# Moving norm tails behind later matmuls and loading layer-1 adaLN weights earlier in a two-layer trunk

## Chip, cores and metric

The kernel runs on the 8 cores of one Trainium2 chip, each core with one prompt of 2048 tokens and 16 running sequences of 8 tokens (128 tokens). The cores exchange nothing. The time is that of the slowest core in device microseconds.

A core has five engines, each with its own instruction stream, which it works through strictly in order: PE (TensorE, matrix multiply into PSUM banks), ACT (ScalarE), DVE (VectorE), POOL (GpSimd) and SP (SyncE). Here POOL and SP mostly issue DMA transfers. Engines wait for each other by semaphores.

## What is computed

Two layers, each a mixer and a channel MLP, every sub-layer behind an RMSNorm with shift, scale and gate from a conditioning vector (adaLN). Cut from the reference:

```python
def trunk(x, c, ...):
    for i in range(2):
        sh1, sc1, g1, sh2, sc2, g2 = split(silu(c) @ w_ada[i] + b_ada[i], 6)
        h = rms_norm(x, norm_g[i, 0]) * (1 + sc1) + sh1
        if i == 0: y = pool_mixer(h)     # trailing means of 2, 4, 8, 16 tokens, minus the token, per-group matmul
        else:      y = sgu_mixer(h)      # gelu(h W_in) = u, v; v = layer_norm(v); (u * (tril(W_s) v + b)) W_out
        x = x + g1 * y
        h = rms_norm(x, norm_g[i, 1]) * (1 + sc2) + sh2
        x = x + g2 * (relu(h @ w1[i]) ** 2 @ w2[i])
    return rms_norm(x, final_g), ...     # and the new pooling buffers and v rows
```

D_MODEL is 1024, D_FF 4096, w_ada is 1024 x 6144 per layer.

## The kernel before

Everything is held transposed: channels on the 128 partitions in 8 chunks (`dc`), tokens along the free axis, the residual `xT` in f32 and the normed `hT` in bf16, both in SBUF for the whole run. Tokens are in five groups: 0 to 3 are the prompt's 512 columns each, group 4 is the 128 sample columns.

**Order.** There is no planner. `S.add` appends an instruction to its engine's list and works out the waits from the regions that it reads and writes, so the order in which the Python code calls it is the order on each engine.

**Weights.** A ring of six SBUF slots of 1 MB (`ring`, NS = 6) takes the weights as "pieces" in the order of the list `pieces`. POOL issues them (line 272), converting f32 to bf16 on the way. Piece i goes to slot i mod 6, and `issue_ready` issues strictly in list order: a piece is issued when `done_piece` has been called for the one six places earlier. Before, the order is 12 adaLN pieces of layer 0, the pooling weights, then for each of MLP 0's eight blocks a w1 piece, a w2 piece and, for blocks 0 to 5, two adaLN pieces of layer 1; then the SGU's and MLP 1's weights.

**`ada_piece`** (line 286) multiplies one adaLN piece: 32 small matmuls into the bank psM (line 293) and 4 evacuations on ACT (line 300). `ada_derive_*` then makes scale and gate factors on DVE.

**`norm_group`** (line 345) is the norm of one token group, in five steps: 8 squares on ACT (line 352, three buffers `sq`); 8 matmuls with a matrix of ones on PE, which sum them (line 355, bank psS); one DVE operation (line 360); Ln and Exp on ACT (lines 363, 365); then the modulation. For a prompt group that is per chunk one operation on DVE (385) and one on ACT (388), for the sample group three small operations on DVE (396, 399, 413), 24 in all, with a scratch `tmp` at the end of `scr`.

**Stages.** `pool_mixer` (layer 0's mixer) goes over the five groups: DVE makes the differences, PE multiplies (577), DVE adds the residual (428). After group g, `pm_after` does the second norm for group g - 1, and after group 4 for groups 3 and 4. `mlp` goes over 40 steps (8 blocks of the hidden dimension x 5 groups): `mm1` is 32 matmuls into psA (455), each of its four banks evacuated on ACT by a ReLU (461) and a square (463); `mm2` is 32 matmuls into psB (480), with the residual on DVE (428; for group 4, 434 and 437). On PE they are staggered: mm1 of step i, then mm2 of step i - 1. There are three banks of each kind. In the last block, each group's next norm is issued one step behind. `sgu` goes over nine tiles (eight of 256 prompt columns, one of 128 sample columns): v matmuls (638), Gelu and sums on ACT (644, 648), the layer norm on DVE (654 to 674, over one shared buffer `vst`), u matmuls (685), the spatial matmuls (700, 703), the output matmuls (714) and the residual (721; for the sample tile 726, 729). Its norms for the second MLP are issued one tile behind: groups 0 to 2 after tiles 2, 4 and 6, groups 3 and 4 after the last tile. The layer norm's gain and bias are loaded into `scr` by SP at the SGU's start (617, 618), the bias at the address where the sample norm has its `tmp`.

## Time and profile before

| | us |
|---|---|
| median of 3 runs | 1791.82 (1786.07 to 1839.74) |
| the profiled execution's own time | 1790.67 |
| its span on the slowest core (core 5) | 1789.1 |
| the other cores' spans | 1782.7 to 1788.8 |
| PE busy | 1398.7 |
| DVE busy | 873.3 |
| ACT busy | 659.6 |

How to read the rows further down: PE, DVE, ACT, POOL, SP are the engines (PEld is the loading of PE's weights). A row of the timeline has start, duration, engine, source line, operation, output <- inputs, shapes and the count of instructions that were merged, then in brackets the idle time before it and what ended it. Matmul ends are modelled, so neighbouring matmul rows can overlap by a fraction of a microsecond, and some matmul records are missing. The chain is the sequence of work that ended last, followed back from the end.

### The profile page before, as it was taken

The numbers are of one execution on the slowest core, as the hardware profiler recorded it, in microseconds if no ns is written. First come the engines' busy times: TensorE is split into PE (matmuls) and PEld (weight loads), VectorE is DVE, ScalarE is ACT, GpSimd is POOL, SyncE is SP. The second block draws the span as 40 slices with busy tenths as digits, with TensorE's granted clock in tenths as the row PEclk, the third lists the DMA queues.
The fourth block names the chain that finished last, engine by engine and source line by source line (L and its number), as shares of the span: only waits on it lengthen the run. The fifth ranks groups of instructions, "written<-read, shape, count | busy, mean of one in ns | idle before, by whom it ended". The sixth has DMA issues, their size and how long they took to land.

```text
span 1789.1 us, 23796 instructions; the slowest of 8 cores (1782.7 to 1789.1 us)
## 1 busy us (share of the span) xinstructions
PE 1398.7 (78%) x7898; PEld 696.6 (39%) x7898; DVE 873.3 (49%) x1683; ACT 659.6 (37%) x1333; POOL 64.5 (4%) x86
## 2 busy tenths in 40 slices
PE   0232327999999999985698898877999999999962
PEld 0110103444444444432355444453444444444421
DVE  0158775344443444455544454445444544544466
ACT  0460335333333333356424342435333333333332
POOL 1010000000000000000000000010000000000000
PEclk9855657999999999997788776887999999999985
DMA  9999001256355256402100000019113222300022
GB/s 216 181 155 117 0 0 27 25 71 80 40 71 85 34 74 92 55 5 35 25 1 1 1 1 1 1 24 142 25 24 48 28 29 40 48 1 1 1 95 106
DMA packets 74040, 89.63 MB, mean 50 GB/s; under 512 B 4401, under 2 KB 56881, under 8 KB 73906
## 3 DMA queue, kind: packets, MB, share of 16 engines
q0 software_dynamic: 58400, 66.30, 28.0%
q1 hardware_dynamic: 15522, 21.81, 4.0%
q8 instruction: 67, 1.10, 0.2%
q14 instruction: 51, 0.42, 0.1%
HBM read 143.84 MB, written 11.01 MB: 87 GB/s over the span
## 4 chain that ended last, share of the span: by engine, by line
PE 65%; DVE 17%; ACT 7%; issue 6%; DMA 3%; another core or an unknown queue 1%; DVEq 1%; POOL 1%; ACTq 0%; POOLq 0%; SPq 0%
PE psA L455 26%; PE psB L480 26%; PE psB L714 4%; PE psS L355 3%; DMA ring<-w_ada 3%; ACT hT_sb L388 2%; DVE hT_sb L385 2%; DVE scr L434 1%; DVE xT_sb L375 1%; DVE scr L539 1%; DVE xT_sb L437 1%; DVE scr L672 1%; ACT sq L352 1%; PE psA L638 1%; DVE scr L670 1%
## 5 line engine op out<-in xcount | busy, mean ns | idle before, releaser
L428 DVE SCALAR_TENSOR_TENSOR xT_sb<-psB,der,xT_sb 128x512 f32<-128x512 f32 x544 | 406.1, 750 | 417.7 <-PE psB L480 370.0
L480 PE MATMUL psB<-aT,ring 128*128 128x512 bf16 (+1 forms) x2560 | 510.2, 353 | 57.9 <-DVE scr L434 45.9
L455 PE MATMUL psA<-hT_sb,ring 128*128 128x512 bf16 (+1 forms) x2560 | 495.2, 352 | 13.3 <-ACT aT L461 13.3
L461 ACT ACTIVATE aT<-psA 128x512 bf16<-128x512 f32 (+1 forms) x320 | 169.6, 530 | 572.5 <-PE psA L455 571.5
L480 PEld LDWEIGHTS psB<-aT,ring 128*128 128x128 bf16 x2560 | 234.6, 99 | 320.8 <-issue 86.6
L455 PEld LDWEIGHTS psA<-hT_sb,ring 128*128 128x128 bf16 x2560 | 232.4, 99 | 263.1 <-issue 28.1
L463 ACT ACTIVATE aT<-aT 128x512 bf16<-128x512 bf16 (+1 forms) x320 | 181.0, 566 | 31.7 <-ACT aT L461 3.0
L352 ACT ACTIVATE sq<-xT_sb 128x512 bf16<-128x512 f32 (+1 forms) x200 | 96.8, 553 | 217.1 <-PE psS L355 185.1
L355 PE MATMUL psS<-sq,ones 128*128 128x512 bf16 (+1 forms) x200 | 73.2, 419 | 56.9 <-ACT sq L352 47.4
L577 PE MATMUL psB<-aT,ring 128*128 128x512 bf16 (+1 forms) x80 | 32.0, 537 | 101.3 <-DVE xT_sb L428 43.0
L385 DVE SCALAR_TENSOR_TENSOR hT_sb<-xT_sb,der,rstd 128x512 bf16<-128x512 f32 x128 | 86.2, 745 | 24.4 <-ACT rstd L365 24.4
L293 PE MATMUL psM<-siluT,ring 128*128 128x17 bf16 x768 | 23.6, 173 | 94.2 <-DMA ring<-w_ada 59.8
L685 PE MATMUL psA<-hT_sb,ring 128*128 128x256 bf16 (+1 forms) x432 | 63.1, 310 | 39.7 <-ACT scr L644 39.6
L434 DVE TENSOR_TENSOR scr<-psB,der 128x128 f32<-128x128 f32 x136 | 39.6, 291 | 102.9 <-PE psB L480 90.3
L388 ACT ACTIVATE hT_sb<-hT_sb,modT 128x512 bf16<-128x512 bf16 x128 | 84.6, 719 | 12.3 <-DVE hT_sb L385 12.1
L714 PE MATMUL psB<-aT,ring 128*128 128x256 bf16 (+1 forms) x576 | 81.9, 319 | 0.2 <-DVE rstd L726 0.2
L714 PEld LDWEIGHTS psB<-aT,ring 128*128 128x128 bf16 x576 | 64.1, 117 | 16.6 <-issue 0.3
L644 ACT ACTIVATE scr<-psA 128x512 f32<-128x512 f32 x26 | 15.4, 594 | 146.8 <-PE psA L641 93.5
L685 PEld LDWEIGHTS psA<-hT_sb,ring 128*128 128x128 bf16 x432 | 44.9, 112 | 56.1 <-issue 45.9
L355 PEld LDWEIGHTS psS<-sq,ones 128*128 128x128 bf16 x200 | 20.5, 103 | 108.4 <-issue 103.9
L293 PEld LDWEIGHTS psM<-siluT,ring 128*128 128x128 bf16 x768 | 22.3, 100 | 96.1 <-issue 96.0
L360 DVE TENSOR_SCALAR rstd<-psS 128x512 f32<-128x512 f32 (+1 forms) x25 | 15.3, 611 | 87.9 <-PE psS L355 87.9
(91 smaller groups left out, 789.2 us busy)
## 6 DMA issues: line engine op xcount, KB each, us to landing
ring<-mlp_w POOLq DMA_DIRECT2D x32, 1024.0 KB, 19.0
ring<-w_ada POOLq DMA_DIRECT2D x24, 1024.0 KB, 35.3
xT_sb<-xT SPq DMA_DIRECT2D x4, 2048.0 KB, 36.1
yT<-xT_sb SPq DMA_DIRECT2D x32, 256.0 KB, 2.1
ring<-sgu_w_in POOLq DMA_DIRECT2D x4, 1024.0 KB, 14.4
ring<-sgu_w_out POOLq DMA_DIRECT2D x2, 1024.0 KB, 10.8
hT_sb<-spT POOLq DMA_DIRECT2D x1, 736.0 KB, 79.1
xT_sb<-xT SPq DMA_DIRECT2D x1, 512.0 KB, 41.8
```

The source lines that it names most:

```text
L352: S.add("act", lambda e, si=si, dc=dc, t0=t0, n=n: e.activation(out=sq[si].ap()[:, 0:n], in_=xT.ap()[:, dc, t0:t0 + n], func=AF.Square), r ...
L355: S.add("pe", lambda e, si=si, dc=dc, n=n: e.matmul(psS.ap()[:, 0:n], ones.ap(), sq[si].ap()[:, 0:n], start=(dc == 0), stop=(dc == NDC - 1 ...
L385: S.add("dve", lambda e, hs=hs, xs=xs, R=R, dc=dc: e.scalar_tensor_tensor(out=hs, in0=xs, scalar=der.ap()[:, l, vA, dc, 0:1], in1=R, op0=A ...
L388: S.add("act", lambda e, hs=hs, dc=dc: e.activation(out=hs, in_=hs, func=AF.Identity, bias=modT.ap()[:, l, vsh, dc, 0:1], scale=1.0), read ...
L428: S.add("dve", lambda e: e.scalar_tensor_tensor(out=xs, in0=ps_ap, scalar=der.ap()[:, l, kG, dout_c, 0:1], in1=xs, op0=ALU.mult, op1=ALU.add),
L434: S.add("dve", lambda e: e.tensor_tensor(out=tmp, in0=ps_ap.rearrange("p (b t) -> p b t", t=8), in1=bc_seq(der.ap(), l, kG, dout_c), op=AL ...
L455: S.add("pe", lambda e, pso=pso, wv=wv, dc=dc, fc=fc, c0=c0, n=n: e.matmul(pso, wv[:, dc, fc * 128:(fc + 1) * 128], hT.ap()[:, dc, c0:c0 + n],
L461: S.add("act", lambda e, av=av, pso=pso: e.activation(out=av, in_=pso, func=AF.Relu), reads=[(("psA", bi), 0, 512)], writes=areg)
L463: S.add("act", lambda e, av=av: e.activation(out=av, in_=av, func=AF.Square), reads=areg, writes=areg)
L480: S.add("pe", lambda e, pso=pso, wv=wv, dc=dc, fc=fc, n=n, ab=ab: e.matmul(pso, wv[:, fc, dc * 128:(dc + 1) * 128], aT[ab].ap()[:, fc, 0:n ...
L685: S.add("pe", lambda e, pso=pso, wv=wv, dc=dc, fc=fc, c0=c0, n=n: e.matmul(pso, wv[:, dc, (fc % 4) * 128:(fc % 4 + 1) * 128], hT.ap()[:, d ...
L714: S.add("pe", lambda e, pso=pso, wv=wv, dco=dco, cc=cc, gT=gT: e.matmul(pso, wv[:, cc, (dco % 4) * 128:(dco % 4 + 1) * 128], gT[cc], start ...
```

## The change

1. **Earlier adaLN pieces.** Five of layer 1's twelve adaLN pieces (0 to 4) move in the weight list to directly behind the pooling weights, and `pm_after` multiplies one after each of the five groups of the pooling mixer. The other seven go to MLP 0's blocks 0 to 3 (two, two, two, one), and the derivation moves from block 5 to block 3.
2. **Norms of layer 0, groups 3 and 4** (`norm_group(0, 1, 3)` and `(0, 1, 4)`) are no longer issued at the end of the pooling mixer but as `lazy` calls in MLP 0: group 3's behind mm1 of step 0, group 4's behind mm1 of step 1.
3. **Norm (1, 0, 4)**, the sample group's norm ahead of the SGU, is issued behind the SGU's first tile (`flush=False` returns it as `tail0`).
4. **Norms (1, 1, 3) and (1, 1, 4)** ahead of MLP 1 come back from `sgu` as `tail1`, a list of three calls of which the first (for tile 6) does nothing, and are issued in MLP 1: the empty one behind mm1 of step 0, both norms behind mm1 of step 1.
5. The sample norm's scratch `tmp` moves from `scr` into the unused columns 128 to 256 of its `rstd` buffer.
6. An assertion at build time that a piece is not used before its load was issued.

```diff
-    ADA1_AFTER_BLK = {0: [0, 1], 1: [2, 3], 2: [4, 5], 3: [6, 7], 4: [8, 9], 5: [10, 11]}
+    ADA1_AFTER_BLK = {0: [5, 6], 1: [7, 8], 2: [9, 10], 3: [11]}
...
     pieces.append(("pool", 0, 0, d_wpool.ap().rearrange("g (cc p) j -> p (g cc) j", p=128), (8, 256)))
+    for a in range(5):
+        pieces.append(("ada", 1, a) + colpiece(d_wada.ap()[1], a * 512))
...
-                    tmp = scr.ap()[:, 3968:4096].rearrange("p (b t) -> p b t", t=8)
-                    treg = [SCR(15872, 16384)]
+                    tmp = rstd[ri].ap()[:, 128:256].rearrange("p (b t) -> p b t", t=8)
+                    treg = [(("rstd", ri), 0, 512)]
...
-    def mlp(l, after_blk=None, after_last=None):
+    def mlp(l, after_blk=None, after_last=None, lazy=(), flush=True):
...
         for i in range(len(steps) + 1):
             if i < len(steps):
                 mm1(i)
+                if lazy and i < 2:
+                    lazy.pop(0)()
+                    while i == 1 and lazy:
+                        lazy.pop(0)()
             if i >= 1:
                 mm2(i - 1)
-        while pending:
-            after_last(pending.pop(0))
+        rest_ = [(lambda g=g: after_last(g)) for g in pending]
+        if flush:
+            for f_ in rest_:
+                f_()
+            return []
+        return rest_
...
+            if lazy:
+                lazy.pop(0)()
             if after_sub is not None:
                 if si >= 1:
-                    after_sub(si - 1)
+                    if si - 1 >= 6:
+                        tail.append(lambda j=si - 1: after_sub(j))
+                    else:
+                        after_sub(si - 1)
                 if si == len(subs) - 1:
-                    after_sub(si)
+                    tail.append(lambda j=si: after_sub(j))
+        return tail
...
     def pm_after(g):
-        if g >= 1:
+        if 1 <= g <= 3:
             norm_group(0, 1, g - 1)
-        if g == 4:
-            norm_group(0, 1, 4)
+        if ada1:
+            ada_piece(1, ada1.pop(0))
...
-    mlp(0, after_blk=mlp0_after_blk, after_last=lambda g: norm_group(1, 0, g))
+    tail0 = mlp(0, after_blk=mlp0_after_blk, after_last=lambda g: norm_group(1, 0, g),
+                lazy=[lambda: norm_group(0, 1, 3), lambda: norm_group(0, 1, 4)], flush=False)
...
-    sgu(after_sub=sgu_after)
+    tail1 = sgu(after_sub=sgu_after, lazy=tail0)
...
-    mlp(1, after_last=final_group)
+    mlp(1, after_last=final_group, lazy=tail1)
```

What this does to the engines' rows, at three places. Line numbers of the changed kernel are a little higher (275 for 272, 358 for 355, 459 for 455, 465 for 461, 484 for 480).

POOL's DMA issues from the pooling weights (`w_pool`) on, before:

```order
L272 DMA ring0<-w_pool 128x8x256
L272 DMA ring1<-mlp_w1 128x8x512
L272 DMA ring2<-mlp_w2 128x4x1024
L272 DMA ring3<-w_ada 128x8x512
L272 DMA ring4<-w_ada 128x8x512
L272 DMA ring5<-mlp_w1 128x8x512
L272 DMA ring0<-mlp_w2 128x4x1024
```

And after, the same place:

```order
L275 DMA ring0<-w_pool 128x8x256
L275 DMA ring1<-w_ada 128x8x512
L275 DMA ring2<-w_ada 128x8x512
L275 DMA ring3<-w_ada 128x8x512
L275 DMA ring4<-w_ada 128x8x512
L275 DMA ring5<-w_ada 128x8x512
L275 DMA ring0<-mlp_w1 128x8x512
L275 DMA ring1<-mlp_w2 128x4x1024
```

MLP 0's first w1 piece moved from slot 1, free early, to slot 0, which the pooling weights hold until the last pooling matmul.

PE at the hand-over from the pooling mixer to MLP 0 (577 and 589 are the pooling matmuls of group 4), before:

```order
L577 MATMUL psB<-aT,ring 128x128 x16
L355 MATMUL psS<-sq,ones 128x512 x8
L355 MATMUL psS<-sq,ones 128x128 x8
L455 MATMUL psA<-hT_sb,ring 128x512 x64
L480 MATMUL psB<-aT,ring 128x512 x32
```

After:

```order
L589 MATMUL psB<-aT,ring 128x128 x16
L296 MATMUL psM<-siluT,ring 128x17 x32
L459 MATMUL psA<-hT_sb,ring 128x512 x32
L358 MATMUL psS<-sq,ones 128x512 x8
L459 MATMUL psA<-hT_sb,ring 128x512 x32
L358 MATMUL psS<-sq,ones 128x128 x8
L484 MATMUL psB<-aT,ring 128x512 x32
```

The statistics of groups 3 and 4 moved behind the first and second mm1. ACT's row moves likewise, here after the change (465 and 467 are the evacuations of step 0's mm1, 355 the squares, 391 the modulation of group 3; before, the squares and the modulation of both groups stood ahead of all evacuations):

```order
L465 ACTIVATE aT<-psA 128x512
L467 ACTIVATE aT<-aT 128x512
L355 ACTIVATE sq<-xT_sb 128x512 x8
L366 ACTIVATE rstd<-rstd 128x512
L368 ACTIVATE rstd<-rstd 128x512
L391 ACTIVATE hT_sb<-hT_sb,modT 128x512 x8
L465 ACTIVATE aT<-psA 128x512
L467 ACTIVATE aT<-aT 128x512
```

On DVE nothing trades places here: the sample group's 24 operations stood and stand directly ahead of the residuals of step 0's mm2.

PE at the hand-over from the SGU to MLP 1 (714 and 728 are the output matmuls of the last tile), before:

```order
L714 MATMUL psB<-aT,ring 128x128 x64
L355 MATMUL psS<-sq,ones 128x512 x8
L355 MATMUL psS<-sq,ones 128x128 x8
L455 MATMUL psA<-hT_sb,ring 128x512 x64
L480 MATMUL psB<-aT,ring 128x512 x32
```

After:

```order
L728 MATMUL psB<-aT,ring 128x128 x64
L459 MATMUL psA<-hT_sb,ring 128x512 x64
L358 MATMUL psS<-sq,ones 128x512 x8
L358 MATMUL psS<-sq,ones 128x128 x8
L484 MATMUL psB<-aT,ring 128x512 x32
```

Both statistics moved behind the two mm1, directly ahead of the first mm2.

## Rows read from the trace of the kernel before

**Rows 1.** The page: PE's to POOL's busy time, and the chain by engine.

```profile
PE 1398.7 (78%) x7898; PEld 696.6 (39%) x7898; DVE 873.3 (49%) x1683; ACT 659.6 (37%) x1333; POOL 64.5 (4%) x86
PE 65%; DVE 17%; ACT 7%; issue 6%; DMA 3%; another core or an unknown queue 1%; DVEq 1%; POOL 1%; ACTq 0%; POOLq 0%; SPq 0%
```

**Rows 2.** Timeline, pooling to MLP 0 (start, duration, engine, line, operation, idle before).

```profile
272.44 0.75 POOL L272 DMA_DIRECT2D ring<-mlp_w  x1 [143.16 <-PE psS L355]
284.32 0.69 ACT L352 ACTIVATE sq<-xT_sb 128x128 bf16<-128x128 f32 x3
287.10 16.00 PE L455 MATMUL psA<-hT_sb,ring 128*128 128x512 bf16 x64
287.34 0.29 DVE L360 TENSOR_SCALAR rstd<-psS 128x128 f32<-128x128 f32 x1 [3.74 <-PE psS L355]
...
296.29 0.60 ACT L461 ACTIVATE aT<-psA 128x512 bf16<-128x512 f32 x1 [0.41 <-PE psA L455]
297.25 0.29 DVE L413 TENSOR_TENSOR hT_sb<-scr,modT 128x128 bf16<-128x128 f32 x1
```

**Rows 3.** The chain in order of time (start, duration): both MLPs' second mm1 pair.

```profile
310.00 6.91 PE psA L455 x32
...
1254.87 6.91 PE psA L455 x32
```

**Rows 4.** Timeline, MLP 0 to SGU, and the SGU's second tile.

```profile
851.33 5.36 ACT L388 ACTIVATE hT_sb<-hT_sb,modT 128x512 bf16<-128x512 bf16 x8 [1.30 <-DVE hT_sb L385]
...
875.06 0.69 DVE L674 CAST scr<-scr 128x1024 bf16<-128x1024 f32 x1
...
899.78 1.89 PE L638 MATMUL psA<-ring,hT_sb 128*128 128x512 bf16 x8
...
902.13 0.60 ACT L644 ACTIVATE scr<-psA 128x512 f32<-128x512 f32 x1 [17.03 <-PE psA L641]
...
911.24 0.69 DVE L674 CAST scr<-scr 128x1024 bf16<-128x1024 f32 x1
```

**Rows 5.** Timeline, SGU to MLP 1.

```profile
1201.41 0.92 POOL L272 DMA_DIRECT2D ring<-mlp_w  x1
...
1214.91 0.61 PE L714 MATMUL psB<-aT,ring 128*128 128x128 bf16 x8 [0.19 <-DVE rstd L726]
...
1220.01 1.28 ACT L363 ACT_TABLE_LOAD   x1 [1.47 <-DVE rstd L360]
...
1223.60 5.36 ACT L388 ACTIVATE hT_sb<-hT_sb,modT 128x512 bf16<-128x512 bf16 x8 [0.95 <-DVE hT_sb L385]
...
1231.36 16.61 PE L455 MATMUL psA<-hT_sb,ring 128*128 128x512 bf16 x64
```

**Rows 6.** Timeline, PE in MLP 0's block 0: adaLN pieces, then mm2.

```profile
339.25 0.96 PE L293 MATMUL psM<-siluT,ring 128*128 128x17 bf16 x32
...
342.17 8.75 PE L480 MATMUL psB<-aT,ring 128*128 128x512 bf16 x32
```

**Rows 7.** Busy time by engine in one group of the pooling mixer.

```profile
core 5: us, PE busy (x) PEld busy (x) DVE busy (x) ACT busy (x) POOL busy (x), PEclk, DMA share, GB/s
197.00:228.00 31.00, 9.99 (x24) 2.79 (x25) 24.15 (x45) 11.03 (x19) 0.00 (x0) 0.61 0.00 0
```

**Rows 8.** DMA issues at 362 to 363.2 and 1200 to 1202: us to landing.

```profile
ring<-w_ada POOLq DMA_DIRECT2D x1, 1024.0 KB, 11.9
...
ring<-mlp_w POOLq DMA_DIRECT2D x1, 1024.0 KB, 15.3
```

**Rows 9.** Timeline, a norm inside MLP 0's last block: squares, mm1, evacuation, mm2.

```profile
781.35 2.71 ACT L352 ACTIVATE sq<-xT_sb 128x512 bf16<-128x512 f32 x5 [4.25 <-PE psS L355]
...
784.41 5.34 PE L455 MATMUL psA<-hT_sb,ring 128*128 128x512 bf16 x24
...
794.11 3.57 PE L455 MATMUL psA<-hT_sb,ring 128*128 128x512 bf16 x8 [4.35 <-ACT aT L461]
...
797.47 8.23 PE L480 MATMUL psB<-aT,ring 128*128 128x512 bf16 x32
```

More of the change, by code:

```diff
@@ L255, in pview @@
     def pview(i):
+        assert i < state["issued"], "ring piece %d consumed before its DMA was issued" % i
         a, b = pieces[i][4]
@@ L439, in add_residual @@
                   reads=xr + treg, writes=xr)
-    def mlp(l, after_blk=None, after_last=None):
+    def mlp(l, after_blk=None, after_last=None, lazy=(), flush=True):
         steps = [(blk, g) for blk in range(8) for g in range(5)]
         pending = []
+        lazy = list(lazy)
         def mm1(si):
@@ L609, in sgu_setup, with sgu @@
         S.add("pool", lambda e: e.dma_start(out=binv.ap(), in_=d_binv.ap()), writes=[("binv", 0, 1)], stream="s_binv")
-    def sgu(after_sub=None):
+    def sgu(after_sub=None, lazy=()):
         l = 1
+        lazy = list(lazy)
+        tail = []
         banks4 = [(psA[0], ("psA", 0)), (psA[1], ("psA", 1)), (psA[2], ("psA", 2)), (psM, "psM")]
@@ L771, in build_program @@
               reads=[SCR(dc * 512, (dc + 1) * 512)], stream="o_nps1")
+    ada1 = list(range(5))
     def pm_after(g):
-        if g >= 1:
+        if 1 <= g <= 3:
             norm_group(0, 1, g - 1)
-        if g == 4:
-            norm_group(0, 1, 4)
+        if ada1:
+            ada_piece(1, ada1.pop(0))
     pool_mixer(after_group=pm_after)
@@ L782, in mlp0_after_blk @@
             ada_piece(1, a_)
-        if blk == 5:
+        if blk == 3:
             ada_derive_A(1, 0)
```

## The prediction

> **What bounds the kernel now.** I read the page first: TensorE (PE) is busy for 78% of the span, and the chain of work that ended last runs on PE for 65% of it, almost all in the two channel MLPs [rows 1]. In the middle of an MLP there is nothing to win by moving other engines' work, and whatever matmuls are added there or taken out count in full. So I looked for stretches where PE stands still, in the timeline around the three places where one stage hands over to the next. At each of them PE waits for the norm tails, the RMSNorm of the last prompt group (group 3, 512 columns) and of the sample group (group 4, 128 columns):
>
> - pooling to MLP 0: the ring slot of the pooling weights comes free at 272.44, the MLP's first matmul starts at 287.10, and its first three runs of 32 matmuls (mm1 of steps 0 and 1, mm2 of step 0; below run one, two, three) are over at 310.00 [rows 2, 3];
> - MLP 0 to the gating mixer (SGU): ACT ends group 3's modulation at 851.33 + 5.36 = 856.7, group 4 follows, and DVE ends the first normalised tile at 875.06 + 0.69 = 875.8 [rows 4];
> - SGU to MLP 1: the last SGU matmuls end at 1215.5, the MLP starts at 1231.36, and the same three runs are over at 1254.87 [rows 3, 5].
>
> The engines work strictly in the order in which the program issues, so what matters is what stands behind what in each engine's row. The change swaps places there; it takes away no work but one load.
>
> **Part 1: five adaLN pieces leave MLP 0.** A pair of such pieces stands between two PE steps from 339.25 to 342.17, 2.9 us [rows 6]; a lone one is one stretch of 0.96. Before, six blocks carry a pair; after, three carry a pair and one a lone piece. PE gains 3 x 2.92 - 0.96 = 7.8 us. In the pooling stage the five are free: in the 31 us of one group DVE works for 24 and sets the pace, PE for 10 and ACT for 11 [rows 7]; each piece adds some 2 us to PE at half clock and four small evacuations to ACT. Without that cover they would cost the 7.8 us again. The derivations on DVE two blocks earlier are as hidden as before.
>
> **Part 2: the price of the earlier weights.** Since five ring slots now hold adaLN pieces, MLP 0's first weight piece gets the slot of the pooling weights. Before, it was loaded during the pooling stage and lay ready; after, it is issued when the last pooling matmul is done, at 272.44 as the piece that takes this slot now [rows 2]. The first of a burst of three landed 11.9 us after its issue, the first of a burst of four or more 15.3 [rows 8]. I take 12, since nothing else moves data at that time: MLP 0 starts at 284.4 (bounds 284.3 and 287.8). So the norm tails that are moved away here win 2.7 us, not 15.
>
> **Part 3: the tails inside MLP 0's first runs.** Call the start T. Run one takes 9.0 us as before, because PE starts at half clock: ACT's evacuation of its fourth bank starts at 296.29, 9.2 after 287.10 [rows 2]. Then PE's next instructions are group 3's eight statistics matmuls. Each needs a square by ACT, and in ACT's row the eight squares stand behind the four evacuations of run one. The last of these ends at T + 10.5, eight squares take 8 x 0.54 = 4.4 [rows 9], and PE gets to run two at T + 15.2. In run two PE fills three banks and needs ACT for the fourth, but ACT first does group 3's modulation. Exactly this order exists already in MLP 0's last block, and there such a run took from 784.41 to 797.47, 13.1 us where 6.9 are usual [rows 3, 9]. That gives T + 28.3. Next are group 4's statistics, again behind run two's evacuations on ACT: 1.5 for the last one, then 2.8 as from 284.32 to 287.10 [rows 2], T + 32.6. PE now starts run three, whose residuals on DVE stand behind group 4's tail of 24 small operations. These took from 287.34 to 297.54 [rows 2], and hid under runs one and two; now they begin with run three. PE fills three banks and waits; the first residual (0.75) ends at T + 32.9 + 10.2 + 0.9 = T + 44, and the other five banks take 4.3 at full clock or 8.9 at half (8 matmuls took 3.57 after a wait [rows 9]); I take 6.5. Run three ends at T + 50.5 = 334.9, against 310.0: 25 us lost, with the 2.7 already in it. The bounds are 22 (the five banks at full clock) and 31 (half clock, the late landing).
>
> **Part 4: the gating mixer's start.** Only group 4's tail is deferred here, to behind the first of the SGU's nine tiles, and its scratch no longer shares an address with the layer norm's bias. The first Gelu can start when ACT has ended group 3 and loaded a table (1.28 [rows 5]), at 858.0. In an undisturbed tile the same chain from Gelu to DVE's last cast takes 902.13 to 911.93, 9.8 [rows 4]; so it ends at 867.8, 8.0 earlier. Behind tile one the tail comes back. On PE 2.2 us of statistics (the 2.8 from 284.32 to 287.10, less the first squares, which are ready by then): tile two's matmuls start at 899.78 - 8.0 + 2.2 = 894.0. On DVE the tail of 10.2 [rows 2], longer by a load of the Ln table (1.28): it ends at 905.7, and only then comes tile two's layer norm, 6 of the 9.8 (the rest is Gelu and squares on ACT, which do not wait for DVE). Tile two's cast ends at 911.7, against 911.93. The 8 us are given back in full: 0, with bounds of -8 (the tail hidden after all) and +3.
>
> The Trainium skill ("ScalarE: Activation LUTs", What ACT_TABLE_LOAD costs) prices a switch of tables at 2.66 us, the load and a drain; the load's row agrees with its 1.28, and no run here shows the drain by itself. By the page the sum would be up to 1.4 us higher.
>
> **Part 5: MLP 1's start.** Of the deferred list the first entry is empty, so both tails stand between run two and run three. The first weights are issued at 1201.41 and land after 15.3 [rows 5, 8]: MLP 1 starts at 1216.7 instead of 1231.36. Runs one and two take 13.8 (2 x 6.91) at full clock, or 16.5 as before after a long idle [rows 5]; PE comes straight from work, so I take 13.8 and they end at 1230.5. From there: 1.5 for evacuations, 4.9 for squares and statistics, 0.7 for DVE's first operation, 9.0 from the end of that to the end of the modulation (the table load's start at 1220.01 to 1228.96 [rows 5]), 2.5 for group 4's statistics: run three starts 18.6 later, at 1249.1. Then the same tail of DVE as in part 3, 18 us, to 1267.2 against 1254.87: 12.5 us lost, bounds 9 and 18.
>
> **Sum.** 1790.7 (the profiled execution's own time, 1.1 under the median of the runs shown) - 7.8 + 25 + 0 + 12.5 = 1820, 1.6% slower.
>
> **Rivals.**
>
> *Tails covered (not slower).* At both MLP starts ACT and DVE finish the tails while PE does runs one and two. Then run three starts at 284.4 + 16.0 = 300.4 instead of 303.1, and at 1230.5 instead of 1248.0: 1790.7 - 7.8 - 2.7 - 17.5 = 1763. It is decided by how long PE waits for group 3's and group 4's statistics: under 2 us each for this. Against it: the squares stand behind the evacuations in ACT's row, and the last block of MLP 0 shows what that costs [rows 9].
>
> *Cold after every wait (slower by over 2%).* After a wait of 4.35 us PE ran at half speed, 8 matmuls in 3.57 after 24 in 5.34 [rows 9]. If MLP 1's first runs, both third runs and what follows one of them all start so, 2.7 comes on top at MLP 1's start, 2.4 at each third run and 1.7 behind one: 1829. The page "TensorE: Matmul & The Clock Gate" of the Trainium skill (Why this matters for your kernels) has the rule that idle gaps between bursts put the engine back to its low clock, which speaks against a schedule that makes new gaps; the row after the wait of 4.35 us agrees.
>
> *Late weights (slower by over 2%).* The first piece of MLP 0 shares the DMA engines with the next one issued right behind it, so that both land after twice 11.9: 12 us more, 1832. For it: the 15.3. Against it: the 11.9, with two pieces behind it.
>
> *SGU keeps its lead.* Tile two does not wait for DVE: 1812. Against it: DVE's strict order.
>
> **How the numbers follow.** My forecast 0.62; cold 0.15; late weights 0.11; lead kept 0.08; tails covered 0.04. Without the last, and with the bounds of parts 3 to 5 not all met at once, the range is 1808 to 1834. Within 2% of 1792 (about what a measurement of this kernel can tell from no change) lies 1756 to 1828. Half of the cold and late cases fall beyond it, and a tenth or so of the forecast's own: slower 0.26, within 0.71, faster 0.03.
>
> **What would show it.** After: PE waiting for a DMA of the first weights for about 10 us before MLP 0; in run two of MLP 0 a wait for ACT; before run three of both MLPs a wait for ACT's squares, in MLP 1 of some 16 us, and inside it a wait of 6 us or more for DVE's residual; SGU's second tile starting its wide DVE operations late by 6 us; blocks 3 to 5 of MLP 0 shorter by 2 to 3 us. If PE's waits at the third runs are short, parts 3 and 5 are wrong; if blocks do not get shorter, part 1 is.

## The result, and the profile after

The changed kernel takes 1817.52 us (median; 1791.89 for the kernel before): a ratio of 1.0139, 95% interval 1.0109 to 1.017, or 25 us slower. The forecast was 1820 (1808 to 1834), "within 2%". The profiled execution took 1814.76, its span 1813.2 on core 4. In some executions of these kernels cores of one die ran at a lower granted clock and took up to 12% longer; the ratios leave these executions out, where they are too many for a median the lowest time is named, and squares_w1_fold, whose profile holds two such cores (2 and 3), is read by medians and by core 0.

The page after, answering [rows 1]: PE does the same 7898 matmuls, and less of the chain lies on it.

```profile
PE 1390.0 (77%) x7898; PEld 693.6 (38%) x7898; DVE 872.8 (48%) x1683; ACT 661.0 (36%) x1335; POOL 64.5 (4%) x86
PE 63%; DVE 17%; ACT 7%; issue 6%; DMA 3%; another core or an unknown queue 1%; DVEq 1%; POOL 1%; ACTq 0%; POOLq 0%
```

To place the 25 us I read five marks in the timeline of each core and took the median over the eight: **A** from the DMA issue that takes the pooling weights' slot to the end of run three of MLP 0 (read as the start of PE's next row); **B** from there to the first POOL operation of the SGU's layer norm (the end of the statistics of tile one's first half); **C** from there to the same place in tile two; **D** from the SGU's last matmul to the end of run three of MLP 1; **E** from there to the end. The SGU's tiles between C and D (some 305) are not in the table. The other rows are the experiments further down.

| us | A | B | C | D | E | time |
|---|---|---|---|---|---|---|
| before | 37.4 | 560.8 | 36.3 | 37.6 | 534.3 | 1791.89 |
| after | 64.3 | 540.2 | 44.0 | 50.7 | 532.7 | 1817.52 |
| ada_only | 40.1 | 553.8 | 36.3 | 39.1 | 534.3 | 1787.20 |
| mlp0_tail_first | 40.1 | 544.9 | 44.0 | 50.7 | 532.6 | 1796.71 (lowest) |
| mlp1_tail_first | 63.6 | 535.3 | 43.8 | 37.6 | 534.8 | 1803.59 |
| sgu_tail_first | 64.4 | 548.0 | 36.3 | 50.5 | 532.7 | 1818.95 |
| dve_tail_behind_mm2 | 54.5 | 541.3 | 44.0 | 40.6 | 536.0 | 1799.41 |
| w1_early | 48.5 | 560.9 | 43.8 | 50.4 | 532.2 | 1818.26 |
| w1_behind_ada | 48.3 | 540.8 | 43.9 | 50.4 | 532.2 | 1796.06 (lowest) |
| squares_first | 23.4 | 570.5 | 36.3 | 23.4 | 535.5 | 1774.04 |
| squares_first_last | 24.9 | 551.6 | 35.4 | 23.4 | 530.6 | 1750.19 |
| squares_w1 | 24.9 | 534.7 | 34.9 | 23.5 | 530.6 | 1728.96 (lowest) |
| squares_w1_fold | 24.9 | 538.3 | 34.8 | 23.7 | 510.2 | 1714.27 |

From before to after: +26.9 in A, -20.6 in B, +7.7 in C, +13.1 in D, -1.6 in E, together +25.5; the part between C and D is 1.0 longer.

Timeline of after from the pooling mixer to MLP 0, answering [rows 2] (start, duration, engine, line, operation, count, idle time before and what ended it):

```profile
273.43 1.62 POOL L275 DMA_DIRECT2D ring<-mlp_w  x2 [142.85 <-PE psB L589]
275.03 1.78 POOL L275 DMA_DIRECT2D ring<-w_ada  x2
276.77 1.67 POOL L275 DMA_DIRECT2D ring<-mlp_w  x2
287.64 9.26 PE L459 MATMUL psA<-hT_sb,ring 128*128 128x512 bf16 x32 [13.89 <-DMA ring<-mlp_w]
298.27 4.25 ACT L355 ACTIVATE sq<-xT_sb 128x512 bf16<-128x512 f32 x8
302.88 5.34 PE L459 MATMUL psA<-hT_sb,ring 128*128 128x512 bf16 x24
306.25 5.36 ACT L391 ACTIVATE hT_sb<-hT_sb,modT 128x512 bf16<-128x512 bf16 x8 [0.96 <-DVE hT_sb L388]
311.51 0.58 ACT L465 ACTIVATE aT<-psA 128x512 bf16<-128x512 f32 x1
312.23 3.26 PE L459 MATMUL psA<-hT_sb,ring 128*128 128x512 bf16 x8 [4.01 <-ACT aT L465]
319.23 4.44 PE L484 MATMUL psB<-aT,ring 128*128 128x512 bf16 x12
329.94 2.06 DVE L431 SCALAR_TENSOR_TENSOR xT_sb<-psB,der,xT_sb 128x512 f32<-128x512 f32 x3
330.83 7.25 PE L484 MATMUL psB<-aT,ring 128*128 128x512 bf16 x20 [7.17 <-DVE xT_sb L431]
```

The chain of after in order of time, answering [rows 3]: the second mm1 pair of each MLP begins at

```profile
338.08 6.91 PE psA L459 x32
...
1280.63 6.91 PE psA L459 x32
```

instead of 310.00 and 1254.87. Every wait forecast for A has its row: the first weights (13.89), squares behind evacuations (an evacuation is ACT's copy of a PSUM bank; ACT reaches the squares at 298.27, the end of the fourth one), an evacuation behind group 3's modulation (4.01), a residual behind the sample group's 24 operations (7.17).

Timeline of after from the SGU to MLP 1, answering [rows 5]:

```profile
1229.61 13.98 PE L459 MATMUL psA<-hT_sb,ring 128*128 128x512 bf16 x64
1244.91 4.25 ACT L355 ACTIVATE sq<-xT_sb 128x512 bf16<-128x512 f32 x8
1245.67 4.22 PE L358 MATMUL psS<-sq,ones 128*128 128x512 bf16 x8 [2.08 <-ACT sq L355]
1250.84 1.28 ACT L366 ACT_TABLE_LOAD   x1 [1.68 <-DVE rstd L363]
1260.24 0.55 PE L358 MATMUL psS<-sq,ones 128*128 128x128 bf16 x3 [10.36 <-ACT sq L355]
1262.22 4.06 PE L484 MATMUL psB<-aT,ring 128*128 128x512 bf16 x12
1272.96 2.06 DVE L431 SCALAR_TENSOR_TENSOR xT_sb<-psB,der,xT_sb 128x512 f32<-128x512 f32 x3
1273.85 6.79 PE L484 MATMUL psB<-aT,ring 128*128 128x512 bf16 x20 [7.57 <-DVE xT_sb L431]
```

PE starts 0.2 us before the last SGU row ends (rows' ends are modelled), and the two runs take 14.0 at full clock (granted 1.00). Then the whole tail, statistics of group 3, modulation on DVE and ACT, squares of group 4, stands between run two and run three: 18.6 us from 1243.6 to 1262.22.

Timeline of after from MLP 0 to the SGU's second tile, answering [rows 4]:

```profile
868.93 5.36 ACT L391 ACTIVATE hT_sb<-hT_sb,modT 128x512 bf16<-128x512 bf16 x8 [0.95 <-DVE hT_sb L388]
874.31 1.28 ACT L658 ACT_TABLE_LOAD   x1
884.22 0.69 DVE L688 CAST scr<-scr 128x1024 bf16<-128x1024 f32 x1
...
910.91 1.28 ACT L366 ACT_TABLE_LOAD   x1 [0.84 <-DVE rstd L363]
912.21 0.31 ACT L366 ACTIVATE rstd<-rstd 128x128 f32<-128x128 f32 x1
...
912.94 1.28 ACT L658 ACT_TABLE_LOAD   x1
...
922.34 0.15 DVE L668 TENSOR_TENSOR lnst<-lnst 128x1 f32<-128x1 f32 x1
...
928.10 0.69 DVE L688 CAST scr<-scr 128x1024 bf16<-128x1024 f32 x1
```

From the end of group 3's modulation (874.29) to the end of the first cast (884.91) it takes 10.6 us, where it was 19.1 (856.7 to 875.8 in [rows 4]). But tile two's layer norm starts at 922.34, right behind the sample group's last operation, and the distance between the tiles grows by 7.7.

### The profile page after: what moved, and what is told of

Its sections match the earlier page's. It is cut to its first block, busy times and chain, and to the rows that moved or that the text cites. A ratio compares the mean times of both kernels' runs of the same rounds, so it can differ in the third digit from the quotient of the medians.

```text
span 1813.2 us, 23770 instructions; the slowest of 8 cores (1803.1 to 1813.2 us)
## 1 busy us (share of the span) xinstructions
PE 1390.0 (77%) x7898; PEld 693.6 (38%) x7898; DVE 872.8 (48%) x1683; ACT 661.0 (36%) x1335; POOL 64.5 (4%) x86
## 4 chain that ended last, share of the span: by engine, by line
PE 63%; DVE 17%; ACT 7%; issue 6%; DMA 3%; another core or an unknown queue 1%; DVEq 1%; POOL 1%; ACTq 0%; POOLq 0%
PE psB L484 25%; PE psA L459 25%; PE psB L728 4%; DMA ring<-w_ada 3%; PE psS L358 2%; ACT hT_sb L391 2%; DVE hT_sb L388 2%; DVE scr L437 1%; DVE xT_sb L378 1%; DVE scr L551 1%; DVE scr L686 1%; ACT sq L355 1%; DVE scr L684 1%; DVE xT_sb L440 1%; PE psA L652 1%
## 5 line engine op out<-in xcount | busy, mean ns | idle before, releaser
L484 PE MATMUL psB<-aT,ring 128*128 128x512 bf16 (+1 forms) x2560 | 516.3, 356 | 73.2 <-DVE scr L437 45.9
L459 PE MATMUL psA<-hT_sb,ring 128*128 128x512 bf16 (+1 forms) x2560 | 492.9, 351 | 30.6 <-ACT aT L465 16.7
L589 PE MATMUL psB<-aT,ring 128*128 128x512 bf16 (+1 forms) x80 | 31.9, 536 | 97.5 <-DVE xT_sb L431 43.0
L699 PE MATMUL psA<-hT_sb,ring 128*128 128x256 bf16 (+1 forms) x432 | 61.1, 302 | 55.0 <-ACT scr L658 54.5
L388 DVE SCALAR_TENSOR_TENSOR hT_sb<-xT_sb,der,rstd 128x512 bf16<-128x512 f32 x128 | 86.2, 746 | 23.7 <-ACT rstd L368 23.7
L296 PE MATMUL psM<-siluT,ring 128*128 128x17 bf16 x768 | 23.7, 174 | 91.6 <-DMA ring<-w_ada 75.6
L391 ACT ACTIVATE hT_sb<-hT_sb,modT 128x512 bf16<-128x512 bf16 x128 | 84.6, 719 | 11.4 <-DVE hT_sb L388 11.4
L363 DVE TENSOR_SCALAR rstd<-psS 128x512 f32<-128x512 f32 (+1 forms) x25 | 15.3, 611 | 134.1 <-PE psS L358 134.1
L303 ACT ACTIVATE modT<-psM,vecs_sb 128x17 f32<-128x17 f32 x96 | 18.2, 271 | 112.4 <-PE psM L296 112.4
## 6 DMA issues: line engine op xcount, KB each, us to landing
xT_sb<-xT SPq DMA_DIRECT2D x4, 2048.0 KB, 36.3
```

What stands on the lines that cost most here:

```text
L388: S.add("dve", lambda e, hs=hs, xs=xs, R=R, dc=dc: e.scalar_tensor_tensor(out=hs, in0=xs, scalar=der.ap()[:, l, vA, dc, 0:1], in1=R, op0=A ...
L391: S.add("act", lambda e, hs=hs, dc=dc: e.activation(out=hs, in_=hs, func=AF.Identity, bias=modT.ap()[:, l, vsh, dc, 0:1], scale=1.0), read ...
L459: S.add("pe", lambda e, pso=pso, wv=wv, dc=dc, fc=fc, c0=c0, n=n: e.matmul(pso, wv[:, dc, fc * 128:(fc + 1) * 128], hT.ap()[:, dc, c0:c0 + n],
L484: S.add("pe", lambda e, pso=pso, wv=wv, dc=dc, fc=fc, n=n, ab=ab: e.matmul(pso, wv[:, fc, dc * 128:(dc + 1) * 128], aT[ab].ap()[:, fc, 0:n ...
L699: S.add("pe", lambda e, pso=pso, wv=wv, dc=dc, fc=fc, c0=c0, n=n: e.matmul(pso, wv[:, dc, (fc % 4) * 128:(fc % 4 + 1) * 128], hT.ap()[:, d ...
```

## Experiments

**Each norm tail put back ahead of its stage, one place at a time.** The first keeps only the adaLN move (and the scratch move), with all tails as before:

```diff
-    tail0 = mlp(0, ..., lazy=[lambda: norm_group(0, 1, 3), lambda: norm_group(0, 1, 4)], flush=False)
+    norm_group(0, 1, 3)
+    norm_group(0, 1, 4)
+    tail0 = mlp(0, ..., flush=False)
...
-    tail1 = sgu(after_sub=sgu_after, lazy=tail0)
+    for f_ in tail0:
+        f_()
+    tail1 = sgu(after_sub=sgu_after)
...
-    mlp(1, after_last=final_group, lazy=tail1)
+    for f_ in tail1:
+        f_()
+    mlp(1, after_last=final_group)
```

> Of the change only the five adaLN pieces in the pooling stage (and the sample norm's new scratch) are kept; all norm tails stand where they stood before. My theory (the tails behind other work are what costs, the moved pieces gain): about 1780, 8 to 14 us under the kernel before, with MLP 0 some 10 us shorter and MLP 0's start no later than before, because the late weights (10.8 to 16.0 us after the slot is free in the changed kernel) land while PE waits for the norm tails anyway (14.7). Rival (late weights cost by themselves): MLP 0 starts several us later than 14.7 after the slot is free and the time is 1785 or more.

Measured: 1787.20, ratio 0.9986 (0.9972 to 0.9999). That is some 2 us under the kernel before, where 8 to 14 were expected. The gain in MLP 0 is there (B: -7.0 of the 7.8), but A got 2.7 longer, D 1.5 (39 instead of 37.6 on five cores; the kernel before has that on three) and the tiles between C and D 1.7. Timeline of ada_only at the start of MLP 0:

```profile
273.45 1.01 PE L296 MATMUL psM<-siluT,ring 128*128 128x17 bf16 x32
275.20 4.27 ACT L355 ACTIVATE sq<-xT_sb 128x512 bf16<-128x512 f32 x8
290.98 9.40 PE L459 MATMUL psA<-hT_sb,ring 128*128 128x512 bf16 x31
```

The fifth piece stands behind the last pooling group, where nothing covers it, and the squares of the norm begin behind its evacuations. PE's wait for the squares is about as long as before (10.8 in all, 9.5 before), only later; no wait for weights is seen, so the rival's reason (late weights) is wrong although its time was met.

The next three are the changed kernel with one of the three edits above each: only the first (mlp0_tail_first), only the third (mlp1_tail_first), only the second (sgu_tail_first).

> The changed kernel with the norms of groups 3 and 4 back ahead of MLP 0. Theory: the 27 us that MLP 0's first three runs lose (from 37.4 to 64.5 after the slot is free) come back, 1789 to 1791. Rival (the late landing of the weights is the loss, not the order): no more than 3 us come back, 1814.

Measured: lowest 1796.71, and 1797.12 for the profiled execution, some 20 us below after; there is no ratio. A falls by 24.2 to 40.1, the very A of ada_only, and B is 4.7 longer. So the deferral in MLP 0 costs the 24 us of A, less than I expected because the baseline now holds the uncovered fifth piece, and gives back the 4.7 of B, which are PE's clock alone (see "The sum" below).

> The changed kernel with both norm tails back ahead of MLP 1. Theory: the stretch from the SGU's last matmul to the end of the third run goes from 50.7 back to 37.6 to 39.2, 1803 to 1805. Rival (tails covered there, and the loss is elsewhere): 1816 or more.

Measured: 1803.59, ratio 1.0058 (1.0035 to 1.0081). D is back at 37.6: MLP 1's start costs 13 us in D, as the forecast had it; E gives 2.1 of it back (534.8 against 532.7), and B is 4.9 shorter by the clock.

> The changed kernel with the sample group's norm back ahead of the SGU. Theory (the 8 us won at the SGU's start are given back at its second tile): first tile 8 us later, second tile's interval 36.3 instead of 44.0, the time within 2 us of the changed kernel, 1815 to 1818. Rival (the lead is kept): 1824.

Measured: 1818.95, ratio 1.0142 (1.0118 to 1.0166), the same as after. C is 36.3 again (7.7 less), B 7.8 longer: what the SGU wins at its start is what it loses at tile two.

**The wait inside run three.** The sample group's modulation goes behind run three's residuals, in both MLPs:

```diff
-    lazy=[..., lambda: norm_group(0, 1, 4)]
+    lazy=[..., lambda: norm_group(0, 1, 4, part="stats")],
+    after_mm2=lambda: norm_group(0, 1, 4, part="mod")
...
                 mm2(i - 1)
+                if i == 1 and after_mm2 is not None:
+                    after_mm2()
```

> The changed kernel with one thing altered in both MLPs: the sample group's modulation (24 DVE operations) is issued behind the residuals of run three instead of ahead of them; the statistics of groups 3 and 4 stay where the change put them. My theory: run three's wait for DVE's residual (7.17 and 7.57 us in the profile after the change) goes, and the 10 us of DVE fit under the next mm1: about 1817.5 - 14.7 = 1803 us (1799 to 1806). Rival: the tail only waits one step further, PE meets it again at the residuals of the second mm2, and the time stays at 1812 to 1818.

Measured: 1799.41, ratio 1.0066 (1.0049 to 1.0082), 18 us less than after. A and D fall by 9.8 and 10.1, more than the waits of 7.2 and 7.6. Timeline of dve_tail_behind_mm2 in MLP 0: run three, then the same place one step on.

```profile
320.01 9.13 PE L484 MATMUL psB<-aT,ring 128*128 128x512 bf16 x31
...
340.11 4.48 PE L484 MATMUL psB<-aT,ring 128*128 128x512 bf16 x20 [1.47 <-DVE xT_sb L431]
```

Run three is one piece now, and the tail meets PE one step later for 1.47 us only, so the rival's mechanism exists at a fifth of its price. What goes beyond the waits is PE's clock, and it is not all kept: E is 3.3 longer than in after, so D and E together win 6.8. In after, run three of MLP 1 was interrupted, and both parts of it ran partly at 1.2 and partly at 2.4 GHz (busy time by stretch; the granted clock is the third number from the end of a row):

```profile
core 4: us, PE busy (x) PEld busy (x) DVE busy (x) ACT busy (x) POOL busy (x), PEclk, DMA share, GB/s
1262.22:1266.30 4.08, 4.06 (x13) 1.38 (x12) 2.33 (x8) 0.62 (x2) 0.00 (x0) 0.67 0.00 0
1273.85:1280.60 6.75, 6.75 (x21) 2.64 (x22) 4.14 (x6) 0.00 (x0) 0.00 (x0) 0.65 0.01 2
```

The 20 matmuls behind the wait of 7.57 took 6.79 us, the 20 behind the wait of 1.47 (in MLP 0, a step further on) took 4.48.

**The first weights loaded early.** MLP 0's first w1 piece directly behind the pooling weights; four adaLN pieces early, blocks 0 to 3 with two each:

```diff
-    ADA1_AFTER_BLK = {0: [5, 6], 1: [7, 8], 2: [9, 10], 3: [11]}
+    ADA1_AFTER_BLK = {0: [4, 5], 1: [6, 7], 2: [8, 9], 3: [10, 11]}
...
-    for a in range(5):
+    pieces.append(("w1", 0, 0) + colpiece(d_w1.ap()[0], 0))
+    for a in range(4):
         pieces.append(("ada", 1, a) + colpiece(d_wada.ap()[1], a * 512))
     for blk in range(8):
-        pieces.append(("w1", 0, blk) + colpiece(d_w1.ap()[0], blk * 512))
+        if blk > 0:
+            pieces.append(("w1", 0, blk) + colpiece(d_w1.ap()[0], blk * 512))
...
-    ada1 = list(range(5))
+    ada1 = list(range(4))
```

> The changed kernel with MLP 0's first w1 piece put ahead of the adaLN pieces in the weight list, so that it is loaded during the pooling stage as before the change; four adaLN pieces instead of five move to the pooling stage, and MLP 0's blocks 0 to 3 take two each. All norm tails stay where the change put them. My theory: MLP 0 starts about 1 us after the pooling weights' slot comes free instead of 14, and one more piece stands in MLP 0 (2 us): about 1817.5 - 13 + 2 = 1806 (1803 to 1809). Rival: the start is not worth its full length, since what comes behind (w2's landing, ACT's squares) then waits longer: 1812 to 1818.

Measured: 1818.26, ratio 1.0174 (1.0159 to 1.0189): no gain, at about the rival's time, but by another wait than it named. A falls by 15.8, and B grows by 20.7. PE's longest wait in MLP 0 of w1_early (total us, times, longest), and POOL's issues there:

```profile
PE psM L298 <- DMA ring<-w_ada: 18.7, 2, 13.1
```

```profile
273.26 0.75 POOL L277 DMA_DIRECT2D ring<-mlp_w  x1 [142.93 <-PE psB L591]
351.65 1.75 POOL L277 DMA_DIRECT2D ring<-w_ada  x2 [77.63 <-PE psA L461]
```

Only one piece could be issued at 273, the next had to wait until the early w1 piece was used up at 351: the list is issued strictly in order, and slot 1 held w1. The two adaLN pieces that block 0 needs at once came too late. The mend is the order of two lines, w1 behind the four adaLN pieces:

> The kernel w1_early with one difference: in the weight list MLP 0's first w1 piece stands behind the four early adaLN pieces instead of ahead of them. It still lies ready at the start; but the slots behind it in the strict order now belong to adaLN pieces that are used up in the pooling stage, so the pieces of block 0 are issued at once and not when the first w1 piece is used up. In w1_early 16 us were won at the start and PE then waited 18.7 us for two adaLN pieces. My theory: that wait goes and the start stays: w1_early's 1818 - 18.5 = 1800 us (1797 to 1804). Rival: another piece of block 1 or 2 is late instead, and the time stays above 1810.

Measured: lowest 1796.06, further 1800.07 and 1804.13, ratio 1.0066 (1.004 to 1.0092), as the theory had it. A stays at 48.3, B is 540.8 again: the start of the weights is worth 16 us, and the wait was the list's order.

**The norms taken apart at both starts.** Built on w1_early: the squares of group 3 go to eight buffers in the unused scratch and stand ahead of mm1, everything else is spread over the first three runs (the comments are added here).

```diff
+    def start_norms(l, what, i):
+        if (what, i) == ("pre", 0):
+            norm_group(l, 1, 3, part="sq")       # 8 squares on ACT, 8 buffers
+        if (what, i) == ("mm1", 0):
+            norm_group(l, 1, 4, part="sq")
+            norm_group(l, 1, 3, part="sums")     # PE, then Ln and Exp
+            norm_group(l, 1, 3, part="modD")     # DVE's half
+        if (what, i) == ("mm1", 1):
+            norm_group(l, 1, 4, part="sums")
+            norm_group(l, 1, 3, part="modA")     # ACT's half
+        if (what, i) == ("mm2", 0):
+            norm_group(l, 1, 4, part="mod")
```

> The kernel w1_early with the norms at both MLP starts taken apart: ACT squares group 3's eight chunks into eight buffers (unused scratch) ahead of mm1 of step 0, so that PE finds them ready behind it; the sample group's squares stand behind step 0's evacuations; the shift of group 3 on ACT stands behind step 1's evacuations and the sample group's modulation on DVE behind run three. The sample group's norm stands ahead of the SGU as before the change. My theory: PE waits at neither start, the three runs with the statistics between them take 23 to 25 us from the end of the stage before, against 37.4 and 37.6 before the change: 1791.9 - 12.5 - 14 - 6 (adaLN) = 1759 (1753 to 1767). Rival: the same work meets PE a step later, at ACT's evacuations or DVE's residuals, and half is given back: 1774 to 1786.

Measured: 1774.04, ratio 0.9926 (0.9911 to 0.994). That is the rival's time, but not by its mechanism: A and D are 23.4 each, as the theory had them, and at both starts PE waits for a residual for 1.5 us at most; the missing 15 us lie in the wait for adaLN pieces of w1_early, inherited with its list (18.7 us again, B 570.5). Timeline of PE in squares_first at MLP 0's start: run one, group 3's sums, group 4's sums and run three, without an idle time before any of them.

```profile
272.69 8.22 PE L481 MATMUL psA<-hT_sb,ring 128*128 128x512 bf16 x32
280.74 1.89 PE L367 MATMUL psS<-scr,ones 128*128 128x512 bf16 x8
...
289.37 0.61 PE L367 MATMUL psS<-sq,ones 128*128 128x128 bf16 x8
...
289.82 7.07 PE L506 MATMUL psB<-aT,ring 128*128 128x512 bf16 x32
```

The eight sums take 1.89 where in after they took 4.22 behind squares that come one by one.

**The same in the last blocks** (squares of group g ahead of the mm2 before its sums, ACT's half behind the next mm1's evacuations), **then the mended weight list, then the final norm's factor 32 folded into its gain:**

```diff
+    def last_norms(what, i, f):
+        g = i - 37
+        if what == "mm1" and 0 <= g <= 3:
+            f(g, "sq")
+        if what == "mm1" and 0 <= i - 38 <= 2:
+            f(i - 38, "modA")
+        g = i - 36
+        if what == "mm2" and 0 <= g <= 3:
+            f(g, "sums")
+            f(g, "modD")
+            if g == 3:
+                f(g, "modA")
```

> The kernel squares_first with the same done in the last block of both MLPs: each group's squares go into eight buffers while PE does the mm2 ahead of its statistics, and in MLP 0 the shift on ACT stands behind the next mm1's evacuations. Before the change PE waited there in MLP 0 for 12.0 (ACT's evacuations) + 12.8 (squares) us and in MLP 1 for 4.3 (squares) us. My theory: most of the 25 us in MLP 0 goes, and 4 in MLP 1: 20 to 28 us less than squares_first. Rival: DVE, which there has modulation and residuals of 12 us for each prompt group, becomes what PE waits for: 0 to 10 us less than squares_first.

Measured: 1750.19, ratio 0.979 (0.9775 to 0.9804), 24 us less than squares_first: the size that the theory gave, but only in part by the waits that it named. In MLP 0's last block PE's waits for evacuations fall from 11.5 to 2.0, those for squares only from 10.6 to 9.3 (the kernel before has 10.9 there, not 12.8), because 9.0 of them are one wait for the sample group's squares, which stay behind the last mm2. Of the 18.9 by which B falls, some 5 are time at the low clock (the excess of "The sum" falls from 12.4 to 7.2 in the median); E falls by 4.9.

> The kernel squares_first_last with the weight list of w1_behind_ada. There too PE waited 18.4 us for two adaLN pieces. My theory: 1750.2 - 18.4 = 1732 us (1727 to 1737). Rival: the wait was partly cover for other engines' work and comes back as waits for ACT or DVE: 1740 to 1750.

Measured: lowest 1728.96 and one of 1729.79, without a ratio; the theory's range holds. B falls by 16.9, against the wait of 18.4 that is gone. PE's waits for DVE in the last 80 us of this kernel (core 3):

```profile
PE psB L506 <- DVE scr L458: 12.5, 5, 11.7
PE psB L506 <- DVE xT_sb L452: 10.3, 2, 7.0
```

> The kernel squares_w1 with the factor 32 of the final norm multiplied into the final gain once, instead of in a DVE operation of its own on every chunk of every group (40 operations, 15 us). In the last 76 us of squares_first_last DVE is busy for 55 to 60 us and PE waits 22.8 us for DVE. My theory: DVE sets the pace there, and most of the 15 us show: 9 to 15 us less than squares_w1. Rival: the pace at the end is set by the output's transfers or the chain of each norm, and 0 to 5 us show.

Measured: 1714.27, ratio 0.9582 (0.9562 to 0.9602), 14.7 less than squares_w1 and inside the theory's range. E falls by 20.4, more than the 15 us of DVE work that are gone; in the medians of the profiled execution B and the tiles between C and D are 3.6 and 3.1 longer, which this edit does not touch. PE's waits for DVE in the last 75 us of this kernel (core 0):

```profile
PE psB L504 <- DVE scr L456: 8.6, 5, 7.8
PE psB L504 <- DVE xT_sb L450: 2.8, 1, 2.8
```

The waits for DVE fall from 22.8 to 11.4. Behind the MLP's last matmul the time to the end falls from 24.3 to 18.5, by the tail's own operations; the 3 us that are left are not traced to a row. This version takes 4.2% less than the kernel before.

## Why the prediction was right, step by step

**What bounds the kernel.** Right: PE has 7898 matmuls in both kernels and is busy for 1382 to 1399 us before and 1383 to 1390 after, over the cores whose matmuls are all in the trace; the time went into its waits at the hand-overs. What the forecast left out is that the stretches between the hand-overs vary too, by the time that PE spends at its low clock (see "The sum").

**Part 1 (adaLN, -7.8).** The price of a pair holds. In after's timeline, answering [rows 6]:

```profile
367.33 0.96 PE L296 MATMUL psM<-siluT,ring 128*128 128x17 bf16 x32
369.43 0.95 PE L296 MATMUL psM<-siluT,ring 128*128 128x17 bf16 x32 [1.14 <-ACT modT L303]
370.24 8.75 PE L484 MATMUL psB<-aT,ring 128*128 128x512 bf16 x32
```

Alone, the move gave -7.0 in B, and -8.2 with the time at the low clock taken off (see "The sum"). "In the pooling stage the five are free" was wrong for the fifth: behind the last group it cost ada_only 2.2 us at the start. In after it costs nothing, because the wait for the weights covers it.

**Part 2 (the weights, start at 284.4).** The mechanism is right, the term was 2 us short: MLP 0 starts 14.2 after the issue on core 4, where I had taken the shorter of two landings (12), and 10.8 to 16.0 over the cores, of which four lie outside the bounds of 11.9 and 15.3. That nothing else moves data at that time did not hold: POOL issues six pieces in a row there (273.43 to 278.44 in the rows above), and in [rows 8] it was the longer burst that had the longer landing. Why the cores differ stays open. The landing counts in full: in w1_behind_ada MLP 0 starts 13.9 earlier behind the issue (median), and A falls by 16.0, in part because run one no longer follows an idle PE (8.20 against 9.26 on core 4).

**Part 3 (MLP 0's first runs, T + 50.5).** The waits held, and two small errors cancel. On core 4, T is 287.64; run two starts at T + 15.2 (15.2 forecast), run three at T + 31.6 (32.6), the first residual ends 43 after T (44), run three ends at T + 50.4 (50.5): it started 1.0 early, and its last five banks took 7.25 instead of 6.5. Median over the cores: 50.1.

**Part 4 (SGU, 0).** B's end came 8.4 earlier between group 3's modulation and the first cast (8.0 forecast), and tile two gave back 7.7. sgu_tail_first shows that the two cancel. The forecast sentence on the Trainium skill ("ScalarE: Activation LUTs", What ACT_TABLE_LOAD costs: 2.66 us for a switch) can be read here: Ln starts at 912.21, 0.02 behind the end of the load of 1.28 that began at 910.91. The row shows the load and nothing more, so the sum by the row was the better one.

**Part 5 (MLP 1, +12.5; 1267.2 less 1254.87 is 12.3).** D grew by 13.1 in the median, 11.5 on the core of the profile before (39.2 there). The landing that was to delay the start did not show: on six cores PE goes straight from the SGU into run one, on core 4 14.1 after the issue. From the end of run two to run three 18.6 were forecast and 18.6 measured; from there to its end 18 and 18.4. mlp1_tail_first gives the same for the whole kernel (13.9).

**The sum.** The terms that missed cancel, and that is luck: A came out 2 longer than forecast by the landing, B 5 shorter. B was to fall by 7.8 and by the SGU's 8.0, 15.8 in all, and fell by 20.6. The rest is PE's clock. I took PE's rows of the two MLP matmuls in B and added up what each took above 0.2155 us per matmul, where that was over 0.5 us. This excess is 14.5 us before, 12.7 to 16.7 over the cores of ada_only and 8.2 to 12.6 over those of after. With it taken off, B is nearly the same on every core of a kernel: 546.3 before, some 538.1 in ada_only, some 529.7 in after. So the pieces gave 8.2 (7.8 forecast) and the SGU's start 8.4 (8.0), and the remaining 2 to 6 us are less time at the low clock. The granted clock of B shows it too (stretch, length, PE's busy time and matmuls, and as third number from the end the granted clock; before on core 5, after on cores 4 and 1):

```profile
309.84:870.65 560.81, 506.61 (x2941) 243.28 (x2939) 263.46 (x478) 221.37 (x443) 24.48 (x30) 0.95 0.40 54
...
337.92:879.91 541.99, 498.05 (x2773) 237.54 (x2771) 255.82 (x453) 215.34 (x413) 20.10 (x25) 0.96 0.30 47
...
332.66:870.67 538.01, 494.05 (x2773) 236.44 (x2771) 255.76 (x453) 215.41 (x413) 20.09 (x25) 0.97 0.31 48
```

The two cores of after have the same 2773 matmuls, and on both PE stands still for 44 us (the length less its busy time), but on one it is busy 4.0 us longer. The excess comes mostly in spells of about 1.85, like the 8.75 of Part 1's rows (granted clock 0.80 there, 1.00 in the run behind it). Among the kernels with after's weight list it is smaller where MLP 0's norms stand behind run one (after, mlp1_tail_first, sgu_tail_first, dve_tail_behind_mm2: 3.5 to 12.6) than where they stand ahead of it (ada_only, mlp0_tail_first: 12.7 to 16.7), so there the deferral gave a part of its cost back. Why it did, and how many spells a core will have, no row tells ahead; no run was made to force one.

The chances of the three classes do not follow from the shares named for them: half of the cold and late cases and a tenth of the forecast's own make 0.19 for "slower", not 0.26.

**The rivals.** "Tails covered" failed at the place that was named for it, PE's wait for the squares, which had to be under 2 us each time. PE's waits of after at MLP 0's start and at MLP 1's (total, times, longest):

```profile
PE psS L358 <- ACT sq L355: 4.4, 4, 2.1
...
PE psS L358 <- ACT sq L355: 12.8, 4, 10.4
```

"Cold after every wait" was half true: run three ran at a granted clock of 0.65 to 0.67 behind its long waits, and the 20 matmuls behind the wait of 7.57 lost 2.3 us by it, but runs one and two of MLP 1 were at full clock, and the 6.5 that the forecast took for five banks held half of it already. The rule that the Trainium skill has for this ("TensorE: Matmul & The Clock Gate", Why this matters for your kernels: gaps between bursts bring the low clock back) agrees with the rows: a lower clock behind the wait of 7.57, none behind the one of 1.47 (4.48 us for 20 matmuls). "Late weights" did not happen to the first piece in after, which started MLP 0 after 16.0 at most and not 24; in w1_early PE waited for two other pieces, by the order of the list. "SGU keeps its lead" fell to DVE's strict order, as the row at 922.34 and sgu_tail_first show.

## What to carry to other kernels

Deferring a piece of work past another stage's start is free only if each of its parts stands where its own engine would be idle: a norm moved as a block puts its squares behind evacuations, its matmuls behind its squares, and its small operations in front of the next residuals, and PE pays at each seam. Taken apart, with buffers enough for the producer to run ahead, the same norms left A at 23.4, three runs and 2.5 us of sums, against 48.3 as blocks with the weights equally early. And where a list is issued strictly in order, ask of every piece moved forward which slot it holds and who stands behind it in the list.

## What the runs showed that was not expected

- A load of 1 MB of weights, issued at the same point of the same program, let PE start after 10.8 us on one core and 16.0 on another; the slowest core sets the time.
- Eight sums on PE take 1.89 us behind finished squares and 4.0 to 4.2 behind squares that ACT makes meanwhile.
- Removing 15 us of DVE work at the end of the kernel shortened the last stretch by 20.4 (the whole kernel by 14.7): PE's waits for DVE halved (22.8 to 11.4), and the tail behind the last matmul lost 5.8.
- The same code took 535.2 to 542.1 us (B of after and mlp1_tail_first by core). With PE's excess at the low clock taken off, it is 529.5 to 530.0 on all sixteen cores.
